# A quarter of the columns of two layer norms computed on GpSimd beside VectorE, and an output written in three parts

## The diff under test

For the first norm of block 0 and the final norm of block 1, VectorE applies mean, deviation, gain and offset to columns 0 to 1535 (in two parts of 768) and GpSimd to columns 1536 to 2047, with three instructions of 128x512 in place of VectorE's fused two. VectorE releases GpSimd after the reciprocal of the deviation. The statistics of block 0's second norm wait for GpSimd's part ahead of their last quarter. The output of block 1 is stored in three parts (768, 768 and 512 columns). `gains_used` for block 0 is now set within its second norm, after the four statistics.

```diff
+SHARE = 3 * CW
...
             for b in range(TB):
+                whole = D if b == 0 else SHARE
                 for half in range(2):
                     sp_.wait_ge(out_ready, 2 * b + half + 1)
-                    sl = slice(half * D // 2, (half + 1) * D // 2)
+                    sl = slice(half * whole // 2, (half + 1) * whole // 2)
                     sp_.dma_start(out[0, b * P:(b + 1) * P, sl], xres[:, b, sl]).then_inc(out_landed, 16)
-            sp_.wait_ge(out_landed, 16 * 2 * TB)
+            sp_.wait_ge(share_done, 2)
+            sp_.dma_start(out[0, P:2 * P, SHARE:D], xres[:, 1, SHARE:D]).then_inc(out_landed, 16)
+            sp_.wait_ge(out_landed, 16 * (2 * TB + 1))
...
             for vec in (GT1, SC2, SH2):
                 diagonals(vec)
 
+            def share_of_norm(b):
+
+                pool.wait_ge(share_ready, b + 1)
+                part = xres[:, b, SHARE:D]
+                g.tensor_scalar(part, part, mv[:, b, 0:1], rstd[:, b:b + 1], ALU.subtract,
+                                ALU.mult).then_inc(share_step, 1)
+                pool.wait_ge(share_step, 3 * b + 1)
+                g.tensor_tensor(part, part, bc[BC_G][:, SHARE:D], ALU.mult).then_inc(share_step, 1)
+                pool.wait_ge(share_step, 3 * b + 2)
+                g.tensor_tensor(part, part, bc[BC_B][:, SHARE:D], ALU.add).then_inc(share_done, 1)
+                pool.wait_ge(share_done, b + 1)
+                pool.sem_inc(share_step, 1)
+
+            share_of_norm(0)
+
...
+            share_of_norm(1)
...
                 if gain is not None:
+                    if shared:
+                        dve.sem_inc(share_ready, 1)
+                    whole = SHARE if shared else w
                     for half in range(2):
-                        sl = slice(half * w // 2, (half + 1) * w // 2)
+                        sl = slice(half * whole // 2, (half + 1) * whole // 2)
...
             def first_norm(b):
                 steps.settle()
-                normalise(b, xres[:, b, :], xres[:, b, :], st2[:, b], bc[BC_G], bc[BC_B], steps.mark)
+                spread(b, xres[:, b, :], st2[:, b])
+                scaled(b, xres[:, b, :], xres[:, b, :], bc[BC_G], bc[BC_B], steps.mark, shared=(b == 0))
                 steps.settle()
-                dve.sem_inc(gains_used, 1)
+                if b > 0:
+                    dve.sem_inc(gains_used, 1)
 
             def second_norm(b):
-                normalise(b, u2[:, b, :], xres[:, b, :]).then_inc(z2_ready, 1)
+
+                if b == 0:
+                    for i in range(4):
+                        if i == 3:
+                            dve.wait_ge(share_done, 1)
+                        steps.mark(v.bn_stats(st2[:, b, i, :], xres[:, b, i * CW:(i + 1) * CW]))
+                    dve.sem_inc(gains_used, 1)
+                    steps.settle()
+                    spread(b, xres[:, b, :], st2[:, b])
+                    scaled(b, u2[:, b, :], xres[:, b, :]).then_inc(z2_ready, 1)
+                else:
+                    normalise(b, u2[:, b, :], xres[:, b, :]).then_inc(z2_ready, 1)
...
             def write_out(b):
-                scaled(b, xres[:, b, :], xres[:, b, :], bc[BC_G], bc[BC_B], lambda ins: ins.then_inc(out_ready, 1))
+                scaled(b, xres[:, b, :], xres[:, b, :], bc[BC_G], bc[BC_B], lambda ins: ins.then_inc(out_ready, 1),
+                       shared=(b == 1))
```

More of the change, by code:

```diff
@@ L398, in build_layer @@
         gains_used = sem("gains_used")
+        share_ready = sem("share_ready")
+        share_step = sem("share_step")
+        share_done = sem("share_done")
         z2_ready = sem("z2_ready")
@@ L893, in spread, with scaled @@
                 norms[0] += 1
-            def scaled(b, dst, src, gain=None, offset=None, half_done=None):
+            def scaled(b, dst, src, gain=None, offset=None, half_done=None, shared=False):
                 w = src.shape[-1]
```

## The program it belongs to

```python
mix = jnp.concatenate([y_lru, y_att], axis=-1) @ w_out[l]
x = layer_norm(DEEPNORM_ALPHA * x + (1.0 + gt1) * mix) * ln1_g[l] + ln1_b[l]
u2 = layer_norm(x) * (1.0 + sc2) + sh2
y_ffn = peer(u2, w_pq[l], peer_sub_keys[l], peer_u[l], peer_v[l])
x = layer_norm(DEEPNORM_ALPHA * x + (1.0 + gt2) * y_ffn) * ln2_g[l] + ln2_b[l]
```

## The kernel as it stood

| | before |
|---|---|
| time, median of 3 runs | 1948.71 us (1945.26 to 1953.07) |
| time of the profiled execution | 1945.9 us |
| span of the profiled execution | 1944.1 us |
| busy PE / DVE / ACT / POOL | 71% / 67% / 12% / 48% of the span |
| DMA | 754.46 MB, mean 388 GB/s |
| chain of waits, by engine | PE 49%, DMA 25%, POOL 15%, DVE 5% |

### Profiler output for the unedited kernel

The page is one execution under the profiler, slowest core; times in us unless marked ns, Lnnn a source line. Parts: engine busy times, 40 slices in busy tenths (PEclk is TensorE's granted clock), DMA queues, the critical chain, the costliest instruction groups (busy, mean ns, idle before and its releaser), DMA issues.

```text
span 1944.1 us, 12001 instructions
## 1 busy us (share of the span) xinstructions
PE 1379.5 (71%) x4176; PEld 730.9 (38%) x4176; DVE 1300.8 (67%) x1778; ACT 224.3 (12%) x464; POOL 939.2 (48%) x640
## 2 busy tenths in 40 slices
PE   6999999999994877979376382663935638356285
PEld 1558864455461636354142131221312213122131
DVE  5769897472376857484856759578686775856736
ACT  1011130021110210110101011010110101101010
POOL 2111111002021858474767757567575675766741
PEclk9999999999997889989697786877968769687698
DMA  9999799888968999999999999999999999999995
GB/s 379 388 363 377 285 380 346 311 328 319 365 272 334 372 420 416 419 414 413 417 421 422 421 422 421 422 420 421 419 422 422 416 422 417 421 422 418 422 416 218
DMA packets 157451, 754.46 MB, mean 388 GB/s; under 512 B 14112, under 2 KB 24528, under 8 KB 89040
## 3 DMA queue, kind: packets, MB, share of 16 engines
q0 software_dynamic: 97664, 629.18, 78.9%
q1 hardware_dynamic: 53792, 117.45, 16.5%
q10 hardware_dynamic: 5936, 7.07, 1.1%
HBM read 751.56 MB, written 2.10 MB: 388 GB/s over the span
## 4 chain that ended last, share of the span: by engine, by line
PE 49%; DMA 25%; POOL 15%; DVE 5%; issue 5%; ACT 1%; ACTq 1%; DVEq 0%; POOLq 0%
PE ps L1701 27%; POOL arena L577 15%; DMA arena<-in_peer_u_dram,eidx 11%; PE ps L1431 9%; DMA arena<-in_peer_v_dram,eidx 8%; PE ps L1470 4%; PE ps L1439 3%; DMA arena<-in_w_ada_dram 3%; DMA arena<-in_w_in_dram 2%; PE ps L1451 2%; DMA tokbuf<-in_w_out_dram 1%; PE ps L1500 1%; DVE arena L941 1%; PE ps L1462 1%; PE ps L1401 1%
## 5 line engine op out<-in xcount | busy, mean ns | idle before, releaser
L1701 PE MATMUL ps<-arena,sm 128*128 128x512 f32 x1488 | 683.2, 619 | 474.7 <-ACT sm L807 432.8
L1312 DVE SCALAR_TENSOR_TENSOR arena<-arena,tokbuf 128x2048 f32<-128x2048 f32 x256 | 585.7, 2292 | 201.3 <-DMA arena<-in_peer_u_dram,eidx 200.7
L1701 PEld LDWEIGHTS ps<-arena,sm 128*128 128x128 f32 x1488 | 291.7, 199 | 863.6 <-ACT sm L807 459.6
L577 POOL DMA_INDIRECT arena<-in_peer_u_dram,eidx x256 | 437.1, 1708 | 358.7 <-PE ps L1701 159.4
L577 POOL DMA_INDIRECT arena<-in_peer_v_dram,eidx x256 | 421.9, 1648 | 222.0 <-PE ps L1701 159.4
L1336 DVE SCALAR_TENSOR_TENSOR lru<-arena,hk,lru 128x2048 f32<-128x2048 f32 x70 | 164.6, 2352 | 218.5 <-DMA arena<-in_peer_v_dram,eidx 218.5
L941 DVE SCALAR_TENSOR_TENSOR arena<-arena,sT 128x1024 f32<-128x1024 f32 (+1 forms) x195 | 218.5, 1120 | 41.0 <-DMA arena<-in_w_ada_dram 35.3
L1431 PE MATMUL ps<-arena,uT 128*128 128x512 f32 x512 | 224.5, 598 | 3.3 <-DMA arena<-in_w_in_dram 2.4
L522 POOL DMA_DIRECT2D arena<-in_w_ada_dram x88 | 63.5, 723 | 329.5 <-DVE arena L941 289.3
L807 ACT ACTIVATE sm<-ident,hk 128x128 f32<-128x128 f32 x186 | 64.1, 393 | 841.5 <-DVE hk L1325 691.2
L1431 PEld LDWEIGHTS ps<-arena,uT 128*128 128x128 f32 x512 | 97.1, 191 | 125.0 <-issue 116.6
(11 more groups left out here) (228 smaller groups left out, 893.3 us busy)
## 6 DMA issues: line engine op xcount, KB each, us to landing
arena<-in_w_ada_dram POOLq DMA_DIRECT2D x88, 1024.0 KB, 10.9
arena<-in_w_in_dram SPq DMA_DIRECT2D x48, 1024.0 KB, 11.3
arena<-in_w_out_dram SPq DMA_DIRECT2D x26, 1024.0 KB, 14.1
lru<-in_w_pq_dram SPq DMA_DIRECT2D x10, 1024.0 KB, 21.6
arena<-in_w_ada_dram SPq DMA_DIRECT2D x8, 1024.0 KB, 8.2
tokbuf<-in_w_out_dram SPq DMA_DIRECT2D x6, 1024.0 KB, 12.5
concatT<-in_w_pq_dram SPq DMA_DIRECT2D x5, 1024.0 KB, 16.3
arena<-in_w_pq_dram SPq DMA_DIRECT2D x4, 1024.0 KB, 12.0
```

The source lines that it names most:

```text
L577: g.indirect_dma_start(out=gathered[:, slot, :], out_offset=None, in_=u_rows if kind == "u" else v_rows, in_offset=bass.IndirectOffsetOnAx ...
L1312: v.scalar_tensor_tensor(out=gathered[:, slot, :], in0=gathered[:, slot, :], scalar=1.0, in1=u2[:, b, :], op0=ALU.mult, op1=ALU.mult, accu ...
L1701: last = t.matmul(y[:, j * 512:(j + 1) * 512], diag[:, n % NDIAG // 4, n % 4, :], gathered[:, slot, j * 512:(j + 1) * 512], start=False, s ...
```

## On the chip

About level: a run takes 0.25% more time than it did.

The changed kernel takes 1953.28 us (median of 20 runs, 1951.47 to 1958.0), the kernel before 1948.48 us (20 runs, 1945.26 to 1956.25). The ratio is 1.0025, 95% interval 1.0016 to 1.0033: 4.8 us slower by the medians, 3.1 to 6.4 us by the interval.

The account below looks back on a forecast made before the run. VectorE was taken to bound the kernel at both norms; 0.5 us at block 0 and about 0.9 us at block 1 sum to 1.4 us gained, giving 1947.3 us, 8 times in 10 between 1943.0 and 1952.5 us.

Parts of the forecast that it names:

- At block 1 nothing follows, so the gain counts directly: Final norm of block 1: VectorE would end at 1939.8 instead of 1941.05, and the kernel's end come about 0.9 us earlier.
- GpSimd's instructions at 0.95 us each, 3.3 us in all: GpSimd's share of each norm: three 128x512 instructions of about 0.95 us, some 3.3 us with waits, ending before VectorE's part.
- VectorE at 0.96 us for 768 columns, 3.9 us in all: Block 0's first norm: four fused VectorE instructions on 768 columns instead of 1024, 1.25 us less than about 5.1 us.
- Block 0 worth 0.5 us, most of it swallowed later: Block 0's first norm: expert choice about 1.2 us earlier, mostly lost in the w_out wait and gathers; 0.5 us counted.
- The strongest way to the other side: Both norms: GpSimd at half the reckoned speed beside VectorE, slowing it too; norms end 2 to 3 us later, 1953 us.
- the 1.2 us that VectorE was to gain: VectorE's part of block 0's first norm shortened by 1.25 us, so z2 and the first expert choice about 1.2 us earlier.

## Afterwards

### Why the prediction was wrong

**The main cause.** The kernel became 4.8 us slower because GpSimd, which had issued its last gather 35 us before the end and had drained 17 us before it, now works until 1942.1 us, and its drain at the end of its program, 7.25 us long, then holds the end of the kernel back to 1949.7 us. The kernel before with a single wait added, which keeps GpSimd in its program until VectorE's last write and moves no arithmetic, was about as slow: ratio 1.0030 (1.0018 to 1.0041), with the same 7.25 us drain, and 4.6 us more behind the last reciprocal in its trace, of the change's 5.9 us. The same wait released at the last reciprocal, some 5 us earlier, cost nothing that can be told (1.0009, interval 1.0000 to 1.0017).

**"At block 1 nothing follows, so the gain counts directly": the step that failed.** The forecast ended the kernel with the third store and reckoned 0.9 us of gain. What follows is GpSimd's exit, that drain. In the traces the tail from the last reciprocal to the end grew from 8.36 to 14.27 us, by 5.9 us; the 4.8 us of the medians have an interval of 3.1 to 6.4 us, which holds it. Of these, 1.0 us is the stores: SyncE is through 9.14 us behind the reciprocal (1944.53 less 1935.39), before 8.14 us (1943.87 less 1935.73). SyncE is later because the third store waits for GpSimd's slow part. The other 4.9 us are the drain, which outlasts the stores. With the forecast's own 3.3 us for GpSimd's part, that part would have ended at about 1939.0 and the drain at about 1946.4 us; the tail would be 11.2 us, still 2.8 us longer than before. That is an estimate from these traces. So by this estimate the placement loses even with GpSimd's part as short as planned. The forecast could have been warned: in the trace before, GpSimd has a drain of 19.6 us that begins with its last gather, though no row of the views that it rested on shows one.

**GpSimd's instructions at 0.95 us each, 3.3 us in all: mis-sized.** They took 2.87, 1.46 and 1.85 us beside VectorE, 6.3 us, and 2.08, 1.26 and 1.26 us when VectorE waited. The size was halved from 1.895 us for 128x1024, an instruction whose two inputs are both broadcast. At block 0 GpSimd's part ended at 526.16 us, 1.1 us behind VectorE's own part and not ahead of it as forecast; it still held nothing up, since only the last quarter of the statistics needs it, and they took 2.47 us in all, as before. The Trainium skill's page "GPSIMD Engine Reference", section "Elementwise — side-by-side cycle accounting", states 4497 ns for a `tensor_tensor` addition on 2048 float32 columns. A quarter of that, 1.12 us, is an estimate for 512 columns; the measured 1.26 us is near it and above it.

**VectorE at 0.96 us for 768 columns, 3.9 us in all: nearly true, and only alone.** With GpSimd idle its four instructions took 1.01 to 1.02 us each. Beside GpSimd the second took 1.33 and the fourth 1.90 us, and the part of the norm on VectorE took 5.27 us at block 0 where the whole had taken 5.14 us. The Trainium skill's page "SBUF — State Buffer", section "Who interferes with whom", says that a VectorE instruction with two inputs in SBUF contends with a GpSimd instruction that reads SBUF. The trace agrees for the second and the fourth instruction; the first and the third, with GpSimd at work beside them too, kept 1.02 and 1.01 us. The same page of the Trainium skill says in its section "Summary: rules for kernel authors" that the second of the two to issue is fully blocked until the first finishes. The records differ: VectorE's second instruction ran from 1936.76 to 1938.09, wholly within GpSimd's first, which ended at 1938.59.

**Block 0 worth 0.5 us, most of it swallowed later: right that little reaches the end, wrong that something is gained there.** From the reciprocal of the first norm to the second norm's output it took 9.04 us, in both traces that have this share, and 8.89 or 8.90 us in the four traces with block 0 as before. With the share of block 0 alone the kernel took 1946.62 us against 1947.17 us, a ratio of 1.0004 (0.9991 to 1.0018): nothing to be told from zero, and 0.5 us could not be seen there.

**The strongest way to the other side.** It named GpSimd at half the speed, slowing VectorE too, with both norms 2 to 3 us later, and 1953 us. GpSimd's part did take twice its time and VectorE was slowed, but that the time came close is luck, as the mechanism is another: block 0 lost 0.15 us, the stores of block 1 come 1.0 us later, and the rest is the exit, which the forecast did not have. The measured 1953.28 us lies beyond the range up to 1952.5 us: of the 5.9 us that the tail grew, 4.9 are that exit.

### What to carry to other kernels

Ask of every engine not only when its last work ends but what its program does after it: before giving an idle engine work at the very end, look up the engine's drain in the records of the trace and count it into the tail. In the kernel before, SyncE is through 8.14 us behind the last reciprocal, so a drain of 7.25 us would have to begin within 0.9 us of it to stay hidden. Those 0.9 us are an estimate from these traces, and they are less than GpSimd's shortest instruction here took, 1.26 us for 128x512.

Size a share for a second engine from that engine's own instruction of the same form, on the same kind of operands, and with the first engine running: here 6.3 us where 3.3 us was reckoned, and nothing was left of the 1.2 us that VectorE was to gain.

### What the runs showed of the hardware

GpSimd's drain at the end of its program took 7.251 to 7.255 us in all five kernels in which it began with no gather under way, whether it followed arithmetic or a bare wait and whether it began 0.4 or 6.8 us behind the reciprocal. Where it began while gathers were still under way, in the two kernels without late work on GpSimd, it took 19.59 and 19.58 us and ended 4.1 us behind the last of their packets. GpSimd's first drain, at the start of the kernel, took 0.17 to 0.19 us, and the final one of VectorE is as long as the instruction ahead of it needs (1.32 us behind one of 1.28 us). What GpSimd does in those 7.25 us no run shows; that it is bound to the gathers it had issued before was not tried.
